# Gate products of a two-layer mixer: units of 320 columns become units of 512 columns

**Profile.** The page is one execution under the profiler, slowest core; times in us unless marked ns, Lnnn a source line. Parts: engine busy times, 40 slices in busy tenths (PEclk is TensorE's granted clock), DMA queues, the critical chain, the costliest instruction groups (busy, mean ns, idle before and its releaser), DMA issues.

```text
span 1349.5 us, 25256 instructions
## 1 busy us (share of the span) xinstructions
PE 1321.6 (98%) x9325; PEld 1248.2 (92%) x9325; DVE 890.0 (66%) x1825; ACT 563.4 (42%) x1256; POOL 78.2 (6%) x99
## 2 busy tenths in 40 slices
PE   5899999999999999999999999999999999999997
PEld 2899999989998999999889999999999999999986
DVE  2687786457665589857875777654766657764355
ACT  1675565234553322223354666532455423223241
POOL 1000000010000001100010000001100000001000
PEclk9999999999999999999999999999999999999999
DMA  9422212122113333365442212122220143214322
GB/s 345 157 64 67 79 40 71 64 73 92 32 33 129 106 111 102 113 176 173 153 148 63 68 40 79 41 63 78 79 71 33 57 146 111 79 40 126 127 77 78
DMA packets 102397, 127.72 MB, mean 95 GB/s; under 512 B 4140, under 2 KB 84744, under 8 KB 102280
## 3 DMA queue, kind: packets, MB, share of 16 engines
q1 hardware_dynamic: 98088, 112.47, 25.6%
q0 software_dynamic: 4192, 13.65, 3.3%
HBM read 119.80 MB, written 6.31 MB: 93 GB/s over the span
## 4 chain that ended last, share of the span: by engine, by line
PE 96%; DVE 1%; issue 1%; DMA 1%; ACT 0%; SPq 0%; POOL 0%; DVEq 0%; ACTq 0%; POOLq 0%
PE G L1615 48%; PE G L1611 15%; PE G L1613 10%; PE BK L1630 8%; PE TO L1731 3%; PE TP L1717 3%; PE S L1708 2%; PE TP L1688 1%; PE S L1710 1%; PE S L1711 1%; PE BK L1645 1%; PE TP L1676 1%; DMA early_raw<-in_w_ada 1%; PE TO L1750 1%; PE S L1664 1%
## 5 line engine op out<-in xcount | busy, mean ns | idle before, releaser
L1615 PE MATMUL G<-h_hi,w_hi 128*128 128x320 f32 x1472 | 249.8, 312 | 0.0
L1615 PE MATMUL G<-h_hi,w_lo 128*128 128x320 f32 x1472 | 248.7, 311 | 0.0
L1615 PE MATMUL G<-h_lo,w_hi 128*128 128x320 f32 x1472 | 246.6, 310 | 0.0
L1228 DVE TENSOR_TENSOR w_lo<-w_raw,w_hi 128x512 fp32r<-128x512 f32 x312 | 205.7, 685 | 49.3 <-ACT w_hi L985 48.8
L1615 PEld LDWEIGHTS G<-h_lo,w_hi 128*128 128x128 f32 x1472 | 222.9, 188 | 0.0
L1615 PEld LDWEIGHTS G<-h_hi,w_hi 128*128 128x128 f32 x1472 | 221.3, 188 | 1.2 <-issue 0.7
L1615 PEld LDWEIGHTS G<-h_hi,w_lo 128*128 128x128 f32 x1472 | 222.0, 188 | 0.0
L985 ACT ACTIVATE w_hi<-w_raw 128x512 fp32r<-128x512 f32 x312 | 181.9, 624 | 54.1 <-DMA w_raw<-in_w_branch 32.4
L1080 ACT ACTIVATE tg<-G 128x320 f32<-128x320 f32 x128 | 55.6, 434 | 214.8 <-PE G L1615 209.2
L1127 ACT ACTIVATE work<-S,neg_max 128x640 f32<-128x640 f32 (+1 forms) x120 | 85.1, 709 | 119.8 <-DVE neg_max L1422 105.9
L1338 DVE SCALAR_TENSOR_TENSOR tg<-tg,BK 128x320 f32<-128x320 f32 x96 | 46.7, 487 | 101.9 <-PE BK L1630 92.3
(11 more groups left out here) (251 smaller groups left out, 1857.4 us busy)
## 6 DMA issues: line engine op xcount, KB each, us to landing
w_raw<-in_w_mgate SPq DMA_DIRECT2D x32, 1024.0 KB, 5.4
w_raw<-in_w_in SPq DMA_DIRECT2D x29, 1024.0 KB, 5.4
w_raw<-in_w_ada SPq DMA_DIRECT2D x17, 1024.0 KB, 5.1
w_raw<-in_w_branch SPq DMA_DIRECT2D x32, 256.0 KB, 5.6
w_raw<-in_w_out SPq DMA_DIRECT2D x8, 1024.0 KB, 5.0
early_raw<-in_w_ada SPq DMA_DIRECT2D x6, 1024.0 KB, 10.6
work<-gate_rows POOLq DMA_DIRECT2D x4, 512.0 KB, 4.9
za<-in_x_prompt POOLq DMA_DIRECT2D x2, 512.0 KB, 8.0
```

What stands on the lines that cost most here:

```text
L1228: V.tensor_tensor(w_lo[:, s.n % 2, a:b, :], raw_rows(s), w_hi[:, s.n % 2, a:b, :].bitcast(F32), ALU.subtract).then_inc(lo_done, 1)
L1615: ins = mm(g[:, 0:HALF], a[:, w, kt, c], b[:, kt, half], start=first, stop=last)
```

**Timings so far.**

- time, median of 3: 1351.1 us (1351.06 to 1351.39)
- span of the profiled execution: 1349.5 us (its own time is not listed)
- TensorE matmul (PE) busy: 1321.6 us, 98%, 9325 matmuls
- VectorE (DVE) busy: 890.0 us, 66%
- ScalarE (ACT) busy: 563.4 us, 42%
- chain that ended last: PE 96%, DVE 1%, issue 1%, DMA 1%
- granted TensorE clock, mean: 0.999

**Reference program.**

```python
gates = jax.nn.sigmoid(h @ p["w_mgate"])            # h: (tokens, 1024), w_mgate: (1024, 4096)
merged = None
for i, y in enumerate(branches):                    # y: (tokens, 256)
    term = gates[..., i * D_MODEL:(i + 1) * D_MODEL] * (y @ p["w_branch"][i])
    merged = term if merged is None else merged + term
out = merged @ p["w_out"]
```

**Modification.** A gate unit now has 512 columns. For each pair of weight pieces, four units take one channel block of one piece against the 512 latent tokens; a fifth takes the 128 context tokens as the stationary operand against both pieces at once. It yields tokens in partitions and the pair's 512 channels in columns; the context's part of `merged` is therefore turned by eight transposes before the output product. Every matmul row block (`kt`) of a gate is a step of its own. `spread` places small steps by columns of large matmul work done, and during gates the due times of loads and splits count columns too (`TICK`).

```diff
+TICK = 5120
+def columns(s):
+    if not isinstance(s, Step) or s.kind not in ("pass", "ztok", "zfeat", "gate", "bseg", "branch"):
+        return 0
+    u = s.of if s.kind == "pass" else s
+    width = 512 if u.kind in ("gate", "bseg", "branch") else HALF if u.kind == "zfeat" else CW * (1 + u.pi)
+    return (2 if s.kind in ("bseg", "branch") else s.seg[1] - s.seg[0]) * (width + 32)
 def spread(main, side):
-    out, at = [], 0
-    for i, m in enumerate(main):
+    out, at, done, total = [], 0, 0, sum(columns(x) for m in main for x in m)
+    for m in main:
         out += m
-        upto = (i + 1) * len(side) // len(main)
+        done += sum(columns(x) for x in m)
+        upto = done * len(side) // total
...
-        def gates(i, pi, q):
-            c = chunk(l, "w_mgate", i * DM + q * CW, branch=i)
-            return c, [[Step("gate", l=l, n=c.n, blk=b, half=h),
-                        Step("branch", l=l, n=c.n, blk=b, half=h, j=2 * q + b, pi=pi)]
-                       for b in range(2) for h in range(2)]
+        def gates(i, pi):
+            out = []
+            for p in range(2):
+                qs = [2 * p, 2 * p + 1] if n_chunk[0] % 2 == 0 else [2 * p + 1, 2 * p]
+                ca, cb = (chunk(l, "w_mgate", i * DM + q * CW, branch=i) for q in qs)
+                own = lambda c, q, b: (c, [Step("gate", l=l, n=c.n, blk=b), Step("branch", l=l, n=c.n, blk=b, j=2 * q + b, pi=pi)])
+                both = (None, [Step("gate", l=l, n=ca.n, blk=2, c=cb.n), Step("branch", l=l, n=ca.n, blk=2, c=cb.n, j=4 * p, pi=pi)])
+                for k, (c, u) in enumerate([own(ca, qs[0], 0), own(ca, qs[0], 1), both, own(cb, qs[1], 0), own(cb, qs[1], 1)]):
+                    steps = []
+                    for q in range(3):
+                        for kt in range(KT):
+                            steps.append(Step("pass", l=l, n=u[0].n, q=q, of=u[0]))
+                            steps[-1].seg = (kt, kt + 1)
+                    u[0].seg = steps.pop().seg
+                    out += [[("chunk", c, 1.2, 1)] * (i == 0 and k in (0, 3)) + [s] for i, s in enumerate(steps)]
+                    out += [[u[0]], [Step("bseg", of=u[1], q=0)], [Step("bseg", of=u[1], q=1)], [u[1]]]
+            return out
...
-        for t in range(2):
-            u[45 + t] = u[45 + t] + [Step("msplit", l=l, t=t)]
-        body += flat(u)
+        u[223] = u[223] + [Step("msplit", l=l, t=0)]
+        body += flat(u) + [Step("msplit", l=l, t=1)]
...
-        if e.kind == "pass":
-            passes += 1
-            out += [s for at, s in due if at == passes]
+        of_gate = e.kind in ("gate", "bseg", "branch") or e.kind == "pass" and e.of.kind == "gate"
+        if of_gate or e.kind == "pass":
+            passes += columns(e) / TICK if of_gate else 1
+            out += [s for at, s in due if at <= passes]
...
-        tg = sb("tg", [P, 2, HALF])
+        tg = sb("tg", [P, 512])
+        tgs = [tg[:, :], catb[:, 512:1024]]
...
+                elif k == "msplit" and s.t == 0:
+                    act.wait_ge(mt_done, s.l + 1)
+                    nc.scalar.activation(h_hi[:, :, 0:P], TP[:, :].rearrange("p (k n) -> p k n", k=KT), ACT.Copy).then_inc(mh_done, 1)
...
-                    half = slice(s.half * HALF, (s.half + 1) * HALF)
                     dve.wait_ge(bk_done, s.bk + 1)
                     dve.wait_ge(big_evac, s.before["big_act"])
-                    t_ = tg[:, s.tg % 2, :]
+                    if s.blk < 2:
+                        t_, prod, dst = tgs[s.tg % 2], BK[:, :], merged[:, s.j, P:TOK]
+                    else:
+                        t_, prod = (x.rearrange("p (b n) -> p b n", b=4) for x in (tgs[s.tg % 2], BK[:, :]))
+                        dst = merged[:, s.j:s.j + 4, 0:P]
...
-                        if token and s.pi:
+                        if token and (s.pi or s.kind == "gate"):
                             ins = mm(g[:, :].rearrange("p (c n) -> p c n", c=2), a[:, kt, t], b[:, 0:2, kt, :], start=first, stop=last)
...
-                            ins = mm(g[:, 0:HALF], a[:, w, kt, c], b[:, kt, half], start=first, stop=last)
+                            ins = mm(g[:, 0:toks.stop - toks.start], a[:, w, kt, c], b[:, kt, toks], start=first, stop=last)
...
+                        if s.blk == 2:
+                            ins = mm(BK[:, :].rearrange("p (c n) -> p c n", c=2), b[:, kt, 0:P], a[:, 0:2, KT + kt, :], start=first, stop=last)
+                        else:
+                            ins = mm(BK[:, :], a[:, w, KT + kt, c], b[:, kt, P:TOK], start=first, stop=last)
...
+                if k == "msplit" and s.t == 0:
+                    tp_free(s)
+                    pe.wait_ge(tg_used, s.before["tg"])
+                    for kt in range(KT):
+                        ins = nc.tensor.transpose(TP[:, kt * P:(kt + 1) * P], merged[:, kt, 0:P], ident)
+                    ins.then_inc(mt_done, 1)
```

More of the change, by code:

```diff
@@ L210, in make_plan @@
         p2 = [tok("w_in", D_V, "dv"), feat(D_GATE, "gate"), feat(A_GATE, "agate"), feat(A_BG, "bg")]
-        p3 = [gates(0, 0, q) for q in range(4)]
+        p3 = gates(0, 0)
         p4 = wide("w_in", (B_KV, "bkv"), (B_Q, "bq"), 4)
         p4b = [feat(B_GATE, "gate")]
-        p5 = [gates(3, 1, q) for q in range(4)]
+        p5 = gates(3, 1)
         p6 = wide("w_in", (C_K, "ck"), (C_Q, "cq"), 0)
         p6b = [tok("w_in", C_V, "cv"), feat(C_GATE, "gate")]
-        p7 = [gates(1, 2, q) for q in range(4)]
-        p8 = [gates(2, 3, q) for q in range(4)]
+        p7 = gates(1, 2)
+        p8 = gates(2, 3)
         p9 = wide("w_out", (0, ""), (CW, ""), 0) + wide("w_out", (2 * CW, ""), (3 * CW, ""), 4)
@@ L289, in make_plan @@
         body += flat(u[:3]) + spread(u[3:], key_groups(l, "D"))
-        m = units(p2) + units(p3)
+        m = units(p2) + p3
         bg = 15 + 2 * 12
@@ L303, in make_plan @@
             body += [Step("vec", l=l, br="B", t=i, part=p) for i, p in (((t - 2, 1), (t - 1, 0)) if t < NT - 1 else ((2, 1), (3, 0)) if t == NT else ()) if i >= 0]
-        m = units(p4b) + units(p5)
+        m = units(p4b) + p5
         m[0] = [("chunk", p4b[0][0], 1, 1)] + m[0][1:]
@@ L312, in make_plan @@
         body += flat(u[:33])
-        body += spread(u[33:] + units(p7), retention_groups(l))
-        u = units(p8)
+        body += spread(u[33:] + p7, retention_groups(l))
+        u = p8
         u[0] = ysplits("C") + [Step("gate_out", l=l)] + u[0]
         for t in range(NT):
-            u[2 + 7 * t] = u[2 + 7 * t] + [Step("xload", l=l, t=t)]
+            u[14 + 40 * t] = u[14 + 40 * t] + [Step("xload", l=l, t=t)]
         for c in range(2):
-            u[36 + 4 * c] = u[36 + 4 * c] + [Step("gate_in", l=l, c=c)]
-        for t in range(2):
-            u[45 + t] = u[45 + t] + [Step("msplit", l=l, t=t)]
-        body += flat(u)
+            u[200 + 22 * c] = u[200 + 22 * c] + [Step("gate_in", l=l, c=c)]
+        u[223] = u[223] + [Step("msplit", l=l, t=0)]
+        body += flat(u) + [Step("msplit", l=l, t=1)]
         u = p9
@@ L368, in make_plan @@
                 load = Step("asplit", l=l, c=a, half=kh)
-                due.append((passes + delay + 1, load))
-                due += [(passes + 7 + 1 * i, Step("adav", l=l, c=a, half=kh, part=i, of=load)) for i in range(4)]
-                due += [(passes + 13 + i, Step("adas", l=l, c=a, half=i)) for i in range(2 * kh)]
+                due.append((passes + (delay + 1), load))
+                due += [(passes + (7 + i), Step("adav", l=l, c=a, half=kh, part=i, of=load)) for i in range(4)]
+                due += [(passes + (12 + i), Step("adas", l=l, c=a, half=i)) for i in range(2 * kh)]
             if c.n in nxt:
@@ L381, in make_plan @@
                     piece.k = 1
-                    at = passes + delay + int(gap * i)
-                    due += [(at, piece), (at + 1 * (delay > 1), Step("lowpart", of=piece))]
+                    at = passes + (delay + int(gap * i))
+                    due += [(at, piece), (at + (delay > 1), Step("lowpart", of=piece))]
             continue
         out.append(e)
-        if e.kind == "pass":
-            passes += 1
-            out += [s for at, s in due if at == passes]
+        of_gate = e.kind in ("gate", "bseg", "branch") or e.kind == "pass" and e.of.kind == "gate"
+        if of_gate or e.kind == "pass":
+            passes += columns(e) / TICK if of_gate else 1
+            out += [s for at, s in due if at <= passes]
             due = [(at, s) for at, s in due if at > passes]
@@ L437, in number @@
             s.pieces = pieces_of[s.n]
-            new = s.j if s.pi and k in ("ztok", "out") else s.n
+            ctx_pair = k == "gate" and s.blk == 2
+            new = s.j if s.pi and k in ("ztok", "out") else s.c if ctx_pair else s.n
             s.pieces = pieces_of[new]
@@ L446, in number @@
                 chunk_used[s.j] = (n["big"], 0)
+            if ctx_pair:
+                chunk_used[s.c] = (n["big"], 0)
             if k == "out":
@@ L462, in number @@
```

(69 more changed lines are left out.)

22 lines of the change are left out of this document (11 added, 11 removed).

**Outcome.** The kernel needs nearly the same time, 0.34% more.

With the larger units the kernel takes 1354.66 us (median, 1351.36 to 1361.54) against 1351.43 us before in the same comparison: 1.0034 times the time, with a 95% interval from 1.0024 to 1.0045. It is slower by about 0.3%, where 1334 us was forecast. The profiled execution took 1353.9 us, its span is 1352.0 us.

What follows compares the result with a forecast made beforehand. TensorE was taken to bound the kernel, the other engines keeping up. From 1351.1 us, 19 us saved in gate matmuls and 2 us added gave 1334.0 us, range 1330 to 1344 us for small waits at new borders.

Steps and rivals of the forecast that it cites:

- The matmul sum: Gate units: two weight pieces fall from 35.2 to 34.0 us; 16 pairs in two layers save 19 us, all on the path.
- The 2 us for the transposes: Cost set against the saving: 16 new transposes at 130 ns each, 2 us.
- the other engines keep up: Condition under which the kernel's sum is TensorE's own time, so that the saved 19 us all lie on the path.
- new borders: Last gate unit now leads into the second row block's split before the output stage: perhaps 1 to 3 us cost.
- Laying attention's steps in by columns should neither add nor remove matmul work: Attention's small steps placed by columns: no matmul work added or removed, only VectorE's demand evened.
- The strongest way to the other side: Pieces must convert within 13.6 us, formerly 17.6; TensorE waiting 0.7 us for each of 32 gate pieces: 22 us, about 1356 us.

**Why the prediction was wrong.**

**The matmul sum was right.** The forecast took two weight pieces from eight units of 4.40 us to five of 6.80 us, 1.2 us saved for each of 16 pairs. In the trace a unit is 6.80 us (1226.90 to 1233.70), and all 19.2 us were saved. The 2 us for the transposes came true as well (2.1 us).

**The step that failed is that the other engines keep up.** The forecast read from 98% busy and an almost waitless TensorE that all 19 us lie on the path, and set 1 to 3 us against them for new borders, beside 2 us of transposes. In fact 22.7 us were given back: 4.1 us in the stages with attention D, 6.6 us with attention B, 4.6 us in retention, 5.9 us in the last gates (2 us of it the transposes), 1.5 us at the output stage, the new border. **The main cause of the outcome is this: TensorE waits for small operations that stand in the in-order queues of VectorE and ScalarE behind larger or later work.** Pauses of over 0.2 us at small matmuls rose by about 12 us, and the half clock behind two of them cost about 3.4 us; some 5 us lie in pauses too short to be put down to a releaser. Changed in separate kernels, three things brought back some 12 us: the small steps at their old places 2.4 us in attention D, shorter operations behind each unit 2.7 us in attention B, shorter conditioning sums 6.9 us in the first layer's retention and last gates (in the profiled run; seven of ten runs of that kernel took 1353.7 to 1355.8 us all the same). The last two leave work out, so they show where the time lies and are no cure. A TensorE that hardly waits only shows that the small steps were in time at the old rhythm; VectorE, at 66% on average, was busy for 47.5 of 50 us where retention and conditioning meet (500 to 550 us before). The Trainium skill says so of the queues ("PSUM — Partial Sum Buffer", section "Engine vs sequencer instructions"): those of ScalarE, VectorE and GpSimd are strict FIFO. The trace agrees: at 574.67 us VectorE does the piece's low part first, and the sums that TensorE waits for only then.

**Units of 512 columns are not free for the engines behind them.** The forecast gave the larger units no cost but the splits'. With the small steps put back to their old places, attention B still stood 37.1 us beyond its matmuls (33.4 us before); with the old units and the small steps laid in by columns 33.5 us. So there the new units are the cause, and not the places of the small steps. When VectorE and ScalarE took only 320 of the 512 columns, 1.4 us a layer came back: the two operations of a unit, 0.69 instead of 0.49 us each, hold up attention's small ones.

**"Laying attention's steps in by columns should neither add nor remove matmul work" was true, and beside the point.** Alone, with the old units, this laying made the kernel slower, 1357.6 us, by 3.1 and 1.8 us in the two stages with attention D. It puts 234 instead of 197 of the 384 small matmuls there into the gates, and 2.0 us in each layer are one wait for a small operation of VectorE.

**The strongest way to the other side was named, but with the wrong wait.** It had TensorE wait 0.7 us for each of the 32 gate pieces. TensorE waited for no gate piece, and 0.7 us in all for two pieces of the output weights; that its 1356 us lies near the measured 1354.7 us is luck. Where a piece was late for the engines that split it, as in the first layer's last gates, TensorE paid for what stood behind the split: conditioning sums, 2.1 us in the profiled run, 7.4 us in that of the kernel with old places, and then time at half clock.

**Why slower, and not just no faster.** At the start of the last gates two 4 KB stores, written element by element, run beside a weight load that no longer has time to spare, and they can delay its end. With these stores moved to the middle of the stage and nothing else changed in the program, the kernel takes 1352.4 us in place of 1354.7, 1.0005 times the time before (0.9991 to 1.0019), and none of its eleven runs reaches 1356 us, where 7 of 20 had been above 1358 us. With the small steps at their old places and the stores moved, 1358.1 us fell to 1351.6 us: issued at 565.0 us in both kernels, the piece's load, which SyncE issued, landed at 576.5 us beside the stores, which GpSimd issued, and at 571.2 us without them. A 512 KB load that stands behind the stores in GpSimd's order moved with them; but at their new place, with the next such load not yet issued, the stores made a 1024 KB load take 13.7 us in place of 5.1. The Trainium skill says of such pairs ("DMA: Bandwidth & Descriptors", section "Issuing engines are not separate DMA queues") that transfers issued by different engines end up on the same 16 DMA engines and interleave. The trace agrees that they get into each other's way, though the load's data packets were not later, only its end. In the profiled run of the changed kernel, at 1353.9 us, the load was not delayed (6.2 us); there the two pauses of 2 us and the half clock behind them are what is left of this kind, and shorter sums took them away.

**What stays open.** The kernel with the stores moved and old places is level with the kernel before, not faster: the waits in attention B and retention remain. The short pauses were not taken apart. None of the changed kernel's runs near 1360 us has a trace, and why the delay strikes in some runs only is not known. How much of attention B's other 2 us a layer comes from the units' ends falling at new moments was not measured by itself.

**What to carry to other kernels.**

When the bounding engine shows no waits, its matmul time is only the most that a cut in matmuls can give; before counting on it, read for each stage how late the small operations on the other engines arrive, and which long operation or load stands in front of them in order. An evacuation that grows with the unit delays everything behind it in its queue, though its total work falls. Keep element-wise stores away from the moment at which a load has no slack; and when one step is moved behind a late load, look at what the next late load will then hold up.

**What the runs showed of the hardware.**

The granted clock of TensorE fell to its lower level after short pauses: 3.4 us at 1.2 GHz after pauses of 2.1 and 1.9 us, 10.2 us around a pause of 7.4 us; after a pause of 2.10 us in another kernel it did not fall at all, and with the old units and the new laying it fell after the first of two pauses of 2.0 us and not after the second. In the changed kernel with the stores moved, the seven runs with a mean clock of 0.998 or more took 1350.95 to 1352.51 us, the four at 0.995 or 0.996 took 1354.62 to 1355.53 us. The one of them with a trace, at 1354.95 us, has both pauses of 2 us and both stretches at half clock, which cost about 3.4 us; that the faster seven have the pauses without the half clock is likely and not shown.

Two stores of 4 KB, written element by element, took 8 to 13 us from issue to landing. Loads beside them landed late in several traces: 256 KB after 11.1 us in place of 5.8, 1024 KB after 13.7 us in place of 5.1. In others a load issued 0.6 us before the stores was not delayed (5.8 us).
